# Two-layer decoder trunk: the embedding product moved from the mixing stage to both ends of the projection, all gates ahead of the experts, five rotating weight slots

### What does this kernel compute?

```python
for i in range(DEPTH):                      # 2 layers, 1024 prompt rows and 8 sample rows, D = 1024, all float32
    z = x @ w_in                            # 1024 x 2216, the projection
    ...                                     # convolution, latent attention, mLSTM from z -> y
    h1 = layer_norm(DN_ALPHA * x + y @ w_out, ln1_g, ln1_b)
    moe = hier_moe(h1, w_group, b_group, w_expert, b_expert, e_gate, e_up, e_down)   # top 2 of 32 experts
    ple = (p @ w_pe) * sigmoid(h1 @ w_pg)   # p: 256 columns per row, an input of the layer
    x = layer_norm(DN_ALPHA * h1 + moe + ple, ln2_g, ln2_b)
```

### Which lines change?

The product p @ w_pe is computed in the projection stage and stored in a new scratch tensor, PLE (the sample tile in PLES): three tiles ahead of the first row tile's turn (head_products), five tiles and the samples as 14 pieces (fill) between the last pieces of the stage's work, in place of dummy products. The mixing stage loads the stored product into op_emb and multiplies it by the sigmoid on VectorE. All nine gates stand ahead of the first expert block; expert weights rotate through five slots from the start, where slots 3 and 4 are first loaded behind the last gate; expert blocks go in pairs from the start. The store of the last value chunk moves ahead, and the first input weights of layer 2 wait for one of the two row gathers instead of both.

```diff
+PLE_HEAD = 3
+PLE_TAIL = TP - PLE_HEAD
+PLE_TURNS = -(-(PLE_TAIL + 1) // 2)
+PLE_FILLS = PLE_TURNS + 2 * PLE_TAIL + 1
...
+            pt = ph.sb("pj_pt", [P, PLE_TAIL + 1, DPLE])
+            p_parts = [(0, pt[:, :, :])]
...
+        wpe_head = z[:, 1, 0:2 * D].rearrange("p (k n) -> p k n", k=2)
+        p_head = cache.parts[0][1][:, :, :].rearrange("p a b -> p (a b)").rearrange("p (t n) -> p t n", n=DPLE)
+        pT_head = q[:, :, :].rearrange("p h n -> p (h n)").rearrange("p (t c n) -> p t c n", c=2, n=P)
+        out_head = cache.parts[0][0][:, :, :].rearrange("p a b -> p (a b)").rearrange("p (t n) -> p t n", n=D)
+        wpe_tail = (b[:, :], xT[:, 1, :, :].rearrange("p c n -> p (c n)"))
+        pT_tail = w[:, 0, 0:(PLE_TAIL + 1) * 2 * P].rearrange("p (t c n) -> p t c n", c=2, n=P)
+        out_tail = [w[:, 1 + j, 0:D] for j in range(PLE_TAIL)]
+        out_samples = w[:, 1 + PLE_TAIL, 0:SCOLS]
+
+        def p_tail(i):
+            first_tile, tiles = [part for part in p_parts if part[0] <= i][-1]
+            return tiles[:, i - first_tile, :]
+
         zp = [ph.ps(f"pj_zp{i}", [P, 512]) for i in range(ZB)]
         f = [ph.ps(f"pj_f{i}", [P, 512]) for i in range(6)]
+        head_banks = (zp[0], zp[1], f[2], f[3], f[0], f[1])
...
+                def values_of_chunk_stored(u):
+                    sp.wait_ge(y_ready, u + 1)
+                    sp.dma_start(d["Y"][rows(u), CONVW + H * VD:], y[:, :]).then_inc(y_stored, 16)
...
+                def load_head():
+                    sp.dma_start(wpe_head, of_layer(d["w_pe"], layer).rearrange("(p k) n -> p k n", k=2)).then_inc(head_in, 16)
+                    sp.dma_start(p_head, of_layer(d["p_all"], layer)[0:PLE_HEAD * P].rearrange("(t p) n -> p t n", p=P)).then_inc(head_in, 16)
+
+                def load_tail_p():
+                    for i, tiles in p_parts:
+                        r = (PLE_HEAD + i) * P
+                        n = tiles.shape[1] * P
+                        sp.dma_start(tiles, of_layer(d["p_all"], layer)[r:r + n].rearrange("(t p) n -> p t n", p=P)).then_inc(tail_p_in, 16)
+
+                def load_tail_w(c):
+                    sp.dma_start(wpe_tail[c], of_layer(d["w_pe"], layer).rearrange("(p k) n -> p k n", k=2)[:, c, :]).then_inc(tail_w_in, 16)
+
                 load(0)
+                load_head()
                 if not entry:
-                    sp.wait_ge(rows_in, 32 * NT * (layer - 1) + 32)
+                    sp.wait_ge(rows_in[0], 16 * NT * (layer - 1) + 16)
...
+                    if t == LAST:
+                        sp.wait_ge(z_done, NZ * LAST)
+                        load_tail_w(1)
...
+                    if t == 0:
+                        sp.wait_ge(ple_stored, 16 * PLE_HEAD)
...
+                    if t + 2 == LAST:
+                        load_tail_p()
+                        load_tail_w(0)
...
+                def head_products():
+                    pe.wait_ge(head_in, 32)
+                    for j in range(PLE_HEAD):
+                        for c in range(2):
+                            last = pe.transpose(f[j // 2][:, (2 * (j % 2) + c) * P:(2 * (j % 2) + c + 1) * P], p_head[:, j, c::2], ident[:, :])
+                        if j % 2 == 1 or j == PLE_HEAD - 1:
+                            last.then_inc(head_turned, 1)
+                    for k in range(2 * PLE_HEAD):
+                        j, n = divmod(k, 2)
+                        if k % 4 == 0:
+                            pe.wait_ge(head_pT, j // 2 + 1)
+                        for c in range(2):
+                            last = pe.matmul(head_banks[k][:, :], pT_head[:, j, c, :], wpe_head[:, c, n * 512:(n + 1) * 512], start=(c == 0), stop=(c == 1))
+                        last.then_inc(head_done, 1)
+
+                def fill(k):
+                    bank = zp[k % 2]
+                    if k < 2:
+                        pe.wait_ge(z_ready, NZ * LAST + 1 + k)
+                    else:
+                        pe.wait_ge(fill_out, k - 1)
+                    if k < PLE_TURNS:
+                        if k == 0:
+                            pe.wait_ge(tail_p_in, 16 * len(p_parts))
+                        for i in range(2 * k, min(2 * k + 2, PLE_TAIL + 1)):
+                            for c in range(2):
+                                at = 2 * (i % 2) + c
+                                last = pe.transpose(bank[:, at * P:(at + 1) * P], p_tail(i)[:, c::2], ident[:, :])
+                    elif k < PLE_FILLS - 1:
+                        j, n = divmod(k - PLE_TURNS, 2)
+                        if j == n == 0:
+                            pe.wait_ge(tail_w_in, 32)
+                        for c in range(2):
+                            last = pe.matmul(bank[:, :], pT_tail[:, j, c, :], wpe_tail[c][:, n * 512:(n + 1) * 512], start=(c == 0), stop=(c == 1))
+                    else:
+                        for c in range(2):
+                            for part, cols in sample_parts():
+                                last = pe.matmul(bank[part, 0:SCOLS], pT_tail[:, PLE_TAIL, c, 0:SROWS], wpe_tail[c][:, cols],
+                                                 start=(c == 0), stop=(c == 1), skip_group_check=True)
+                    last.then_inc(fill_done, 1)
...
-                if not entry:
-                    pe.wait_ge(added, 1)
-                    kept_busy(pe, f[0][:, :], ident, 4)
-                else:
+                if entry:
                     pe.wait_ge(d["sw"]["ident_loaded"], 16)
+                head_products()
                 rows_turned(0)
+                pe.wait_ge(head_out, 2)
                 for t in range(NT + 1):
                     u = t - 1
                     part(t, 0)
@@ -662,11 +754,16 @@
                         pe.wait_ge(mp_loaded, 80)
                         pe.wait_ge(ml_loaded, 48)
                         pe.wait_ge(started, 13)
+                        pe.wait_ge(head_out, 2 * PLE_HEAD)
                     if is_chunk(u):
                         queries_keys_turned(u)
                     part(t, 1)
+                    if u == LAST:
+                        fill(5)
                     if is_tile(u):
                         latents_turned(u)
+                    if u == LAST:
+                        fill(6)
                     part(t, 2)
                     if t == LAST:
                         pe.wait_ge(xT_ready, 2 * NT)
@@ -684,8 +781,8 @@
                     if is_chunk(u):
                         values(u)
                         if t == LAST:
-                            pe.wait_ge(q_out, 2 * u + 2)
-                            kept_busy(pe, f[4][:, :], ident, 1)
+                            fill(0)
+                            fill(1)
                         gate_columns(u)
                     part(t, 5)
                     if is_chunk(u):
@@ -695,13 +792,19 @@
                         rows_turned(t + 1)
                     part(t, 7)
                     if u == LAST:
+                        fill(7)
                         state_turned()
+                        fill(8)
                     if t == LAST:
-                        kept_busy(pe, f[4][:, :], ident, 1)
+                        fill(2)
+                        fill(3)
                     if is_tile(u):
                         queries_turned(u)
+                    if t == LAST:
+                        fill(4)
                     if u == LAST:
-                        kept_busy(pe, zp[1][:, :], ident, 5)
+                        for k in range(9, PLE_FILLS):
+                            fill(k)
                     part(t, 8)
                     if is_chunk(u):
                         state_terms(u)
...
+                def head_turned_out(i):
+                    lo, hi = 2 * i, min(2 * i + 2, PLE_HEAD)
+                    act.wait_ge(head_turned, i + 1)
+                    act.activation(pT_head[:, lo:hi, :, :].rearrange("p t c n -> p (t c n)"), f[i][:, 0:(hi - lo) * 2 * P], ACT.Copy).then_inc(head_pT, 1)
+
+                def head_product_out(k):
+                    j, n = divmod(k, 2)
+                    act.wait_ge(head_done, k + 1)
+                    act.activation(out_head[:, j, n * 512:(n + 1) * 512], head_banks[k][:, :], ACT.Copy).then_inc(head_out, 1)
+                    if n == 1:
+                        act.wait_ge(head_out, k + 1)
+                        act.dma_start(d["PLE"][rows(j)], out_head[:, j, :]).then_inc(ple_stored, 16)
+
+                def filled_out(k):
+                    bank = zp[k % 2]
+                    act.wait_ge(fill_done, k + 1)
+                    if k < PLE_TURNS:
+                        lo, hi = 2 * k, min(2 * k + 2, PLE_TAIL + 1)
+                        act.activation(pT_tail[:, lo:hi, :, :].rearrange("p t c n -> p (t c n)"), bank[:, 0:(hi - lo) * 2 * P], ACT.Copy).then_inc(fill_out, 1)
+                    elif k < PLE_FILLS - 1:
+                        j, n = divmod(k - PLE_TURNS, 2)
```

(173 more changed lines are left out.)

115 lines of the change are left out of this document (32 added, 83 removed).

### What did one profiled run look like?

The page is one execution under the profiler, slowest core; times in us unless marked ns, Lnnn a source line. Parts: engine busy times, 40 slices in busy tenths (PEclk is TensorE's granted clock), DMA queues, the critical chain, the costliest instruction groups (busy, mean ns, idle before and its releaser), DMA issues. The chain is left out here.

```text
span 2396.9 us, 39431 instructions
## 1 busy us (share of the span) xinstructions
PE 2238.1 (93%) x14524; PEld 1161.0 (48%) x14524; DVE 1162.3 (48%) x2954; ACT 729.7 (30%) x1454; POOL 336.6 (14%) x514
## 2 busy tenths in 40 slices
PE   7999997989999999999699999788999999999986
PEld 3555554657455443333255555455655544333333
DVE  3454545765786322222445554566668762222226
ACT  2555554543211111000145554544423011110012
POOL 1021006830000300000100000197000020000012
PEclk9999999999999999999899999999999999999998
DMA  9467117643520969999752422575424147899976
GB/s 353 162 247 263 60 55 200 165 118 121 197 58 5 359 243 376 416 420 416 276 190 94 126 68 62 143 201 135 149 75 151 31 170 294 331 400 421 420 320 251
DMA packets 229640, 511.85 MB, mean 214 GB/s; under 512 B 60614, under 2 KB 138382, under 8 KB 204088
## 3 DMA queue, kind: packets, MB, share of 16 engines
q1 hardware_dynamic: 181192, 385.63, 44.6%
q0 software_dynamic: 27136, 85.62, 10.1%
q10 hardware_dynamic: 21120, 38.07, 4.3%
HBM read 382.90 MB, written 126.32 MB: 212 GB/s over the span
## 5 line engine op out<-in xcount | busy, mean ns | idle before, releaser
L524 PE MATMUL pj_zp<-pj_w,pj_xT 128*128 128x512 f32 (+1 forms) x1280 | 503.8, 541 | 8.7 <-DMA pj_w<-in_w_in 8.6
L524 PEld LDWEIGHTS pj_zp<-pj_w,pj_xT 128*128 128x128 f32 x1280 | 225.4, 192 | 206.5 <-issue 191.4
L2390 PE MATMUL op_bank<-ex_wgu,h 128*32 128x512 f32 x2688 | 298.5, 600 | 11.0 <-DMA ex_wgu<-in_e_up 10.1
L2208 PE MATMUL op_bank<-op_wout,op_hT 128*128 128x512 f32 x512 | 224.9, 597 | 1.5 <-DVE op_hT L2691 1.5
L2390 PEld LDWEIGHTS op_bank<-ex_wgu,h 128*32 128x32 f32 x2688 | 86.6, 111 | 207.5 <-issue 204.5
L2952 DVE TENSOR_TENSOR ex_h<-ex_sil,op_bank 128x256 f32<-128x256 f32 x42 | 17.7, 422 | 348.5 <-ACT ex_sil L2589 348.5
L2208 PEld LDWEIGHTS op_bank<-op_wout,op_hT 128*128 128x128 f32 x512 | 96.7, 192 | 117.2 <-issue 115.1
L2410 PE MATMUL op_bank<-ex_wd,ex_hT 128*32 128x512 f32 x1344 | 149.5, 593 | 2.6 <-DVE ex_hT L2961 1.4
L1283 ACT ACTIVATE at_p<-at_s,at_nmx 128x640 f32<-128x640 f32 (+7 forms) x128 | 94.8, 740 | 160.1 <-DVE at_nmx L1246 159.7
L2589 ACT ACTIVATE ex_sil<-op_bank 128x256 f32<-128x256 f32 x42 | 16.1, 383 | 414.9 <-PE op_bank L2390 414.9
L2280 PE MATMUL op_bank<-op_wpg,op_hT 128*128 128x512 f32 x256 | 112.7, 593 | 0.0
(11 more groups left out here) (496 smaller groups left out, 3451.8 us busy)
## 6 DMA issues: line engine op xcount, KB each, us to landing
ex_wgu<-in_e_gate SPq DMA_DIRECT2D x64, 1024.0 KB, 13.2
ex_wgu<-in_e_up SPq DMA_DIRECT2D x64, 1024.0 KB, 15.3
ex_wd<-in_e_down SPq DMA_DIRECT2D x64, 1024.0 KB, 18.1
h<-scratch_XR SPq DMA_DIRECT2D x42, 512.0 KB, 17.2
scratch_XR<-pj_zero POOLq DMA_DIRECT2D x38, 512.0 KB, 7.8
pj_w<-in_w_in SPq DMA_DIRECT2D x8, 2048.0 KB, 19.0
pc_ckv<-in_cache_ckv SPq DMA_DIRECT2D x200, 64.0 KB, 1.9
cv_cch<-scratch_Z POOLq DMA_DIRECT2D x48, 256.0 KB, 4.3
```

The lines of the kernel that those rows point to most:

```text
L524: last = pe.matmul(zp[c % ZB][:, 0:cn], xT[:, t % 2, k, :], w[:, k, c0:c0 + cn], start=(k == 0), stop=(k == KC - 1), skip_group_check=True)
L2208: last = pe.matmul(op[n][:, :], hT[:, t, c, :], wout[:, c, n * 512:(n + 1) * 512], start=(c == 0), stop=(c == KC - 1))
L2390: last = pe.matmul(gu[q % 2][part], xT[q % 2][:, c, part], wgu[s][:, :, c, :], start=(c == 0), stop=(c == KC - 1), skip_group_check=True)
```

### How long did it take before?

| what | value |
|---|---|
| time, median of 3 (all three) | 2402.66 us (2401.33, 2405.78, 2402.66) |
| the profiled execution: its own time, its span | 2399.43 us, 2396.9 us |
| TensorE busy | 2238.1 us (93%) |
| turning of p for the embedding product (L2247), both layers | 7.9 us |
| sample tile's embedding product (L2190, op_wpe), both layers | 2.1 us |
| dummy products in the projection (L235, pj_f and pj_zp), both layers | 13.1 and 8.9 us |
| one pass of a gate product in the chain that ended last | 16 passes in 6.87 us, 0.43 us each |
| layer 2: end of tile 0's gate, the only one ahead of the last logits' turn | 1928.1 us |
| sample tile's gate product, one layer | 3.6 us |
| layer 2: first issue of expert 3's weights | 2028.55 us |
| layer 2: last copy of the expert stage ends, its row store follows | 2321.6 us |

### What did the forecast say?

TensorE was taken as the nearest limit, with DMA at 420 GB/s close beside it in the expert stage. 2402.7 - 28 (later stages) + 20 (tails) + 7 (heads) = 2401.7, less 1 for shorter gate waits: 2401 us, range 2387 to 2414.

### What happened to the run time?

The kernel needs nearly the same time, 0.16% more.

The changed kernel takes 2404.49 us (median of 20, 2401.92 to 2409.30) against 2401.35 us (median of 20, 2395.57 to 2405.78) for the kernel before: ratio 1.0016, 95% interval [1.0009, 1.0023]. That is 3 to 4 us slower. The profiled execution has a span of 2402.9 us, 6.0 us over the one before; the medians differ by 3.1, so about half of these 6 us is how one execution differs from the next.

The account below looks back on a forecast made before the run.

Parts of the forecast that it names:

- within 0.2%: Whole kernel: the case of no measurable change from the time before, given chance 0.28.
- the sign: Whole kernel: 2401 us forecast from 2402.7 before; chance of faster 0.40, of slower 0.32.
- Work taken out of the mixing stages: Mixing stage, both layers: some 34 us of TensorE work leaves per layer; about 14 reach the end, 28 in all.
- The reason: Expert stage: weight transfers start no earlier, then about 111 MB need 265 us at 420 GB/s, against some 280 before.
- Head of layer 1: Start of layer 1's projection: 1.4 MB ahead of input weights and 24 cold passes ahead of the first turn cost about 6 us.
- Head of layer 2: Start of layer 2's projection: TensorE idled there, so the moved products cost only about 1 us.
- Tails: End of each projection: about 19 us of passes and turns replace dummies and waits, last product stored; about 10 us per layer.
- the sum: Whole kernel: 2402.7 - 28 + 20 + 7 = 2401.7 us, from later stages, tails and heads; 1 us then taken off.

### Why was the prediction right on the large terms and missed the outcome?

The prediction was 2401 us, no measurable change and if anything 2 us faster; measured were 3 to 4 us more, ratio 1.0016 [1.0009, 1.0023]. The range, 2387 to 2414 us, holds it, and "within 0.2%" fits the size, but the sign is wrong.

The main cause of the measured outcome: two effects of about 30 us cancel. With the embedding products and their traffic taken out of the projection, the changed kernel needed 2369.8 us against 2398.9 us before, so its mixing and expert stages gain 29 us. Doing the products in the projection costs (1.0016 - 0.9879) x 2400 = 33 us, of which the traces show 30 in heads and projections. With the loads and stores kept and the products alone left out (0.9968), the traffic by itself costs 21 us by the same arithmetic, and the products on top of it 12 more. These two are not shares of the 33 us: products and transfers run side by side, and a run with the products and without their transfers would be needed to say what the products cost by themselves.

- **Work taken out of the mixing stages, some 34 us per layer, of which 14 would reach the end: right.** Measured 16.8 and 13.2 us, 30 instead of 28 in all.
- **The reason, that the stream of expert weights and rows starts no earlier and its 111 MB then bound the stage: right.** Expert 3's weights were asked for 102.1 us after the last logits (100.6 before), and the DMA engines ran at 420 GB/s from 2080 to 2300 us. The full transfers ran out about 267 us after that request, and about 280 us after it in the kernel before, close to the 265 and 280 us of the forecast. With a third of most experts' weight bytes left out, the changed kernel got 40 us faster and the kernel before only 16 us. It is not the whole reason: even then, the change brought 26 us per layer and not 34.
- **Head of layer 1, 6 us from 24 cold passes and 1.4 MB ahead of the weights: size about right (7.5), cause incomplete.** In the changed kernel the first input product started at 26.0 us instead of 16.1, behind the moved products and not behind weights, as the prediction had it. But without the products and with their loads and stores the head still took 59.2 us, against 60.1 with and 52.3 without both, so the transfers are about as long a way. The prediction counted 1.4 MB of loads and left out 1.6 MB of stores; at the 376 GB/s of this stretch the 3.0 MB are 8 us, an estimate.
- **Head of layer 2, 1 us because TensorE idled there: the step that failed.** Measured 4.2 us, and the traffic sets it: 68.4 us with the transfers and no products, 68.2 in the changed kernel, 63.8 without both, and in the changed kernel TensorE waited 2.9 and 0.7 us for input weights there. The last part of TensorE's idle time was a wait for transfers (4.4 and 1.9 us for input weights before), and work for an idle engine that brings its own transfers lengthens that wait.
- **Tails, 10 us each: right, a little high.** Measured 8.7 and 8.0 us. The part of TensorE was as predicted: its last product came 8.3 us later in both layers. The last store added next to nothing: the wait at the barrier was 4.1 and 5.0 us, against 3.6 and 5.2 before.
- **Not in the sum at all:** 7.7 us in the two traces in places that the diff hardly touches. The part of the mixing stage up to the last logits grew by 2.0 and 3.6 us, attention of layer 1 by 1.4, the last combination by 1.0, and sample attention of layer 2 gave 0.3 back. The part up to the last logits took 159.0 to 164.5 us in the eight traces, and 160.2 to 160.7 in the two runs without products in the projection, whose mixing stage has the changed kernel's code (one of them loads other rows in place of the product); so much of this is how one execution differs from the next, and what the rest is stays open. Against the sum, the heads cost 4.7 us more and these places 7.7, while the tails cost 3.3 us less and the later stages gained 2 more; that is the distance of 7 us between the sum and the traces. By the medians the change was forecast at -1.7 us and measured at +3.1, a distance of 5, since the two profiled executions lie further apart than the medians. That it is not more is partly luck: the tails and the later stages erred the other way, by 5 us together.

A rival that the prediction didn't have: that putting all gates in front is itself a loss, since it holds back the weights. The run with the products moved and the old order of gates tells against it: 2428.2 us, 24 us slower than the changed kernel (its expert blocks and weight slots were the old ones too). There TensorE ran out of gates at 838.7 us and waited 20.1 us in layer 1 (40.6 us in both layers) for the scattered rows, which were asked for 68 to 77 us after the last logits in every version. Work in front of the experts is needed to cover that time. What the new order is worth without the move was not run.

By the Trainium skill, page "DMA: Bandwidth & Descriptors", section "Issuing engines are not separate DMA queues", transfers issued by the scalar, sync or gpsimd engine run on the same 16 DMA engines and interleave. The trace agrees: with the loads that SyncE issues (1.4 MB) and the stores that ScalarE issues (1.6 MB) kept and the products left out, the first product of layer 1 started 6.2 us later, at the input weights' landing. The same page, in "Where 436 GB/s comes from", puts the fabric's ceiling at 435 GB/s and says that about 358 binds transfers between HBM and SBUF; the note on its measured sizes, just above, gives about 358 for a core when both cores of the HBM domain are streaming. The trace shows 420 GB/s over whole windows of 40 us of such transfers on this one core, which runs by itself, so here the 358 did not bind.

### What carries over to other kernels?

Work moved into an engine's idle time costs what its transfers cost, if the idle time was itself a wait for transfers: look at the DMA share of the stretch before counting idle time as free. Work taken off the busy engine shortens a stage only down to the next chain, so ask which chains run beside it (here the scatter of rows, some 75 us, and 111 MB of weights and rows, 265 us at 420 GB/s) and when each of them can start. Such a move and the order around it are to be tried together: the move alone cost 27 us, and with gates, expert blocks and weight slots reordered it was nearly free.

### What was not expected of the hardware?

With 3.0 MB added to a stretch that already ran its DMA engines at a share of 1.00 (16 to 60 us), and no products, the first input product started 6.2 us later (22.40 against 16.19 us). The added bytes at the measured rate would be 8 us, although half of them are stores asked for at 9 us, after the first two loads of weights (5.4 and 7.4 us). And after short waits for rows and weights TensorE's granted clock fell for a while: 0.88, 0.96 and 0.91 in the windows from 2040, 2120 and 2160 us, 1.00 in the kernel before in the windows from 2000, 2040 and 2160 us (and 0.96 in one later, from 2240). These are means over a window of an engine that runs at 1.2 or 2.4 GHz. In one place TensorE waited 2.5 us for rows from 2068.0 us, worked for 2 us, and waited 3.1 us for up weights from 2072.5. The granted clock was 1.00 up to 2070 us, 0.50 by 2071, still 0.50 at 2079 and full again from 2081. The 8 turns between the waits took 1.97 us instead of 1.16, and the 64 passes behind them 9.55 us instead of 7.07, so 5.6 us of waits cost 8.9:

```profile
2070.50 1.97 PE L2394 MATMUL op_bank<-ident,h 128*128 128x128 f32 x8 [2.48 <-DMA h<-scratch_XR]
2075.57 9.55 PE L2480 MATMUL op_bank<-ex_wgu,h 128*32 128x512 f32 x64 [3.10 <-DMA ex_wgu<-in_e_up]
2086.82 7.07 PE L2480 MATMUL op_bank<-ex_wgu,h 128*32 128x512 f32 x64 [1.70 <-DMA ex_wgu<-in_e_up]
```
